# Eight row buffers in place of ten, and four query-weight chunks that stay on the chip

### What does this kernel compute?

```
q = (xt @ w_q).reshape(T, 8, 2, 128)                 # queries, 2048 columns
s = einsum('thpd,hpnd->thpn', q, sub_keys)           # scores against 2 x 128 keys per head
eidx = top 16 of the sums of the two top-16 lists    # 128 picks per token
act = gelu(einsum('cd,ckd->ck', x, u_tab[eidx]))     # u row of every pick
out = einsum('ck,ckd->cd', gates * act, v_tab[eidx]) # v row of every pick
```

### Which lines change?

The number of row buffers falls from ten to eight. The freed two buffers, 4096 columns, hold four chunks of the second layer's query weights: rows 0 to 511 of the first 1024 columns of `w_q`. They are loaded once, by four DMAs ahead of `ple_chain(0)` on SyncE's queue, after waits for `scored` 3 and `gates_done` 4, and both tiles' `ASK` read them in place of ring chunks 0 to 3. `ask0_` has four ring chunks per tile instead of eight. `w_ri` and `asked(0, tt)` keep their addresses, which now lie in the space of the staying chunks, so GpSimd no longer waits for `scored` ahead of pick 8. That pick now waits for a used row, as all later ones do.

```
-ROWS = 10
+ROWS, STAYING = 8, 4
...
-            ("ask0_", 8), ("keys0_", 1), ("ask1_", 8), ("keys1_", 1))),
+            ("ask0_", DT - STAYING), ("keys0_", 1), ("ask1_", 8), ("keys1_", 1))),
...
+        staying = [big[:, ROWS * ROW + c * D:ROWS * ROW + (c + 1) * D] for c in range(STAYING)]
...
+            sync.wait_ge(S["scored"], 3)
+            sync.wait_ge(S["gates_done"], 4)
+            for c in range(STAYING):
+                sync.dma_start(staying[c], w[c * P:(c + 1) * P, 0:SLOT]).then_inc(staying_loaded, 16)
             for q in range(TT):
                 ple_chain(q)
...
-                    for c in range(DT):
-                        load(first[f"ask{z}_{q}"] + c, w[c * P:(c + 1) * P, z * SLOT:(z + 1) * SLOT])
+                    skip = 0 if z else STAYING
+                    for c in range(skip, DT):
+                        load(first[f"ask{z}_{q}"] + c - skip, w[c * P:(c + 1) * P, z * SLOT:(z + 1) * SLOT])
...
-                            w = chunk(first[f"ask{z}_{q}"] + c)
+                            stays = z == 0 and c < STAYING
+                            if stays:
+                                pe.wait_ge(staying_loaded, 16 * STAYING)
+                                w = staying[c]
+                            else:
+                                w = chunk(first[f"ask{z}_{q}"] + c - (0 if z else STAYING))
...
-                            last.then_inc(w_used, 1)
+                            if not stays:
+                                last.then_inc(w_used, 1)
...
-                        used_through(act, f"ask{z}_{q}", 8)
+                        used_through(act, f"ask{z}_{q}", 8 if z else DT - STAYING)
...
                     if k >= ROWS:
                         pool.wait_ge(S["rows_used"], k + 1 - ROWS)
-                    elif k == ROWS - 2:
-                        pool.wait_ge(S["scored"], 3)
```

More of the change, by code:

```diff
@@ L254, in program @@
         keys_loaded, gates_loaded = sem("keys_loaded"), sem("gates_loaded")
-        early_loaded, late_loaded = sem("early_loaded"), sem("late_loaded")
+        early_loaded, late_loaded, staying_loaded = sem("early_loaded"), sem("late_loaded"), sem("staying_loaded")
         rows_loaded = [sem(f"rows_loaded{k}") for k in range(ROWS)]
@@ L309, in program @@
         sq_sums = small[:, 2048:2048 + T]
-        w_ri = big[:, (ROWS - 1) * ROW:ROWS * ROW]
-        CHAIN = ROWS * ROW
+        w_ri = big[:, (ROWS + 1) * ROW:(ROWS + 2) * ROW]
+        CHAIN = (ROWS + 2) * ROW
+        staying = [big[:, ROWS * ROW + c * D:ROWS * ROW + (c + 1) * D] for c in range(STAYING)]
         at = lambda a, n: big[:, CHAIN + a:CHAIN + a + n]
@@ L340, in asked @@
         def asked(z, tt):
-            return scr if z else big[:, (ROWS - 2) * ROW + tt * D:(ROWS - 2) * ROW + (tt + 1) * D]
+            return scr if z else big[:, ROWS * ROW + tt * D:ROWS * ROW + (tt + 1) * D]
         def ask_bank(z, tt):
```

### What does the profiler show before the change?

The page is one execution under the profiler, slowest core; times in us unless marked ns, Lnnn a source line. Parts: engine busy times, 40 slices in busy tenths (PEclk is TensorE's granted clock), DMA queues, the critical chain, the costliest instruction groups (busy, mean ns, idle before and its releaser), DMA issues.

```text
span 2743.6 us, 30448 instructions
## 1 busy us (share of the span) xinstructions
PE 2511.3 (92%) x10712; PEld 1286.4 (47%) x10712; DVE 1372.7 (50%) x3805; ACT 622.5 (23%) x1461; POOL 495.1 (18%) x534
## 2 busy tenths in 40 slices
PE   9899999999999999999987889989899899788786
PEld 6744444444444444996433334436344346333332
DVE  2411222212212213657677775785675775678753
ACT  0300100101001001232222242332332432332212
POOL 1000000000000000003333332332322332333331
PEclk9999999999999999999999999999999999999999
DMA  7689999999999996359999999999999999999995
GB/s 249 261 332 410 429 429 428 428 429 428 429 428 428 428 428 272 124 215 389 419 421 421 421 419 375 419 420 418 420 418 417 405 388 405 398 401 421 421 422 211
DMA packets 135687, 1058.03 MB, mean 386 GB/s; under 512 B 15745, under 2 KB 16169, under 8 KB 45473
## 3 DMA queue, kind: packets, MB, share of 16 engines
q0 software_dynamic: 75104, 540.07, 48.0%
q1 hardware_dynamic: 60480, 516.70, 45.7%
HBM read 1055.64 MB, written 2.63 MB: 386 GB/s over the span
## 4 chain that ended last, share of the span: by engine, by line
PE 56%; DMA 27%; DVE 12%; ACT 3%; issue 2%; POOL 0%; SPq 0%; DVEq 0%; POOLq 0%
PE ps L1187 16%; PE ps L733 15%; DMA big<-in_uv,small 14%; DMA big<-in_w_gate_up 13%; PE ps L887 5%; PE ps L723 4%; DVE big L2092 4%; PE ps L984 2%; PE ps L1140 2%; PE ps L1000 2%; PE ps L769 1%; PE ps L583 1%; PE ps L655 1%; ACT small L1600 1%; PE ps L751 1%
## 5 line engine op out<-in xcount | busy, mean ns | idle before, releaser
L1187 PE MATMUL ps<-big,small 128*128 128x512 f32 x2048 | 986.9, 631 | 188.8 <-ACT small L1600 188.5
L2253 POOL DMA_INDIRECT big<-in_uv,small x512 | 484.5, 946 | 2158.8 <-DVE small L2072 1188.2
L1187 PEld LDWEIGHTS ps<-big,small 128*128 128x128 f32 x2048 | 397.1, 201 | 721.6 <-issue 440.8
L2092 DVE SCALAR_TENSOR_TENSOR big<-big,ps 128x1024 f32<-128x1024 f32 x512 | 611.5, 1216 | 208.2 <-DMA big<-in_uv,small 208.0
L733 PE MATMUL ps<-big 128*64 128x512 f32 x3072 | 701.4, 600 | 11.4 <-DMA big<-in_w_gate_up 7.5
L733 PEld LDWEIGHTS ps<-big 128*64 128x64 f32 x3072 | 205.3, 137 | 397.5 <-issue 356.4
L1600 ACT ACTIVATE small<-con,small 128x128 f32<-128x128 f32 x512 | 177.6, 394 | 315.0 <-DVE small L2121 267.0
L1837 DVE COPY big<-ps 128x512 f32<-128x512 f32 x32 | 22.1, 691 | 417.4 <-PE ps L733 417.4
L1823 DVE TENSOR_TENSOR big<-ps,big 128x256 f32<-128x256 f32 x64 | 27.2, 424 | 284.4 <-PE ps L751 284.4
L1595 ACT ACTIVATE small<-small 128x2 f32<-128x2 f32 x224 | 45.7, 204 | 479.3 <-DVE big L2092 478.9
L887 PEld LDWEIGHTS ps<-hT,ring 128*128 128x128 f32 x1152 | 131.8, 192 | 8.9 <-issue 7.3
(11 more groups left out here) (329 smaller groups left out, 1981.9 us busy)
## 6 DMA issues: line engine op xcount, KB each, us to landing
big<-in_w_gate_up SPq DMA_DIRECT2D x128, 2048.0 KB, 21.0
big<-in_w_down SPq DMA_DIRECT2D x64, 2048.0 KB, 22.4
ring<-in_peer_w_q SPq DMA_DIRECT2D x48, 512.0 KB, 9.9
ring<-in_w_kv SPq DMA_DIRECT2D x22, 512.0 KB, 9.9
ring<-in_w_in SPq DMA_DIRECT2D x16, 512.0 KB, 7.8
ring<-in_a_w_in SPq DMA_DIRECT2D x16, 512.0 KB, 4.7
big<-in_uv,small POOLq DMA_INDIRECT x512, 15.7
ring<-in_ple_w_gate SPq DMA_DIRECT2D x16, 512.0 KB, 9.7
```

Of the source, the lines that this page charges most:

```text
L1187: last = pe.matmul(ps[:, out_bank(f) + z, :], diagonal(k), rows(k)[:, D + z * BANK:D + (z + 1) * BANK], start=(k % PHASE == 0), stop=((k + ...
L2092: ins = dve.scalar_tensor_tensor(r, r, 1.0, tok, op0=ALU.mult, op1=ALU.mult, accum_out=dots[:, k % PICKS:k % PICKS + 1])
L2253: pool.indirect_dma_start(out=rows(k), out_offset=None, in_=io[f"uv{n // UNITS}"], in_offset=bass.IndirectOffsetOnAxis(ap=rows_at[:, at:at ...
```

### How long did it take before?

| | |
|---|---|
| median of three runs | 2747.93 us (2738.9 to 2751.32) |
| profiled execution, its own time | 2745.76 us |
| its span, first to last instruction | 2743.6 us |
| TensorE busy in the span | 92% |
| VectorE, ScalarE, GpSimd busy | 50%, 23%, 18% |
| moved by DMA | 1058 MB, of which 540 MB are rows |

### What did the forecast say?

The second half was taken as one full DMA stream, cut by three stretches where TensorE sets the pace and rows pile up. Bytes 5.0 - 5.0 + 0, buffers 5.0 + 1.0 + 4.3 + 3.0: +13.3 us, 2761 us, range 2748 to 2775.

### What happened to the run time?

Run time went up by 0.57%.

The changed kernel takes 2760.14 us (median of 7 runs, 2753.52 to 2763.73) against 2747.93 us (median of 7, where the table ahead says three, 2738.9 to 2751.32). The ratio is 1.0057 with a 95% interval of 1.0045 to 1.007: slower by 12 to 19 us. The forecast was 2761.

The account below looks back on a forecast made before the run.

Parts of the forecast that it names:

- Staying loads: Four weight loads issued from about 1252 us, where the DMA engines are full to 1660 us: +5.0 us, between 4 and 5.
- Pick 8 waits for a used row: Issued about 1258 to 1260 us instead of 1252.60; seven rows are queued, so the stream does not run dry: 0.
- Full streams: Where DMA is full, rows have 10.9 us to land instead of 16.0, above the 6.5 us floor: 0, up to +2.
- End of the first pile-up: About 1700 us, where TensorE stops setting the pace: two rows less in stock, passed on whole, +5.0 us (3.2 to 5.0).
- 1830 to 2145 us: At 1830 to 1870 us the shortest landing, 9.8 us, falls below the floor by 3: +1.0 us (0 to 3).
- tile 0's saving: Four fewer ring loads from 1876.41 us, in a full stream up to 2145 us: -5.0 us, other end -3.
- Tile 1's saving: Four fewer ring loads from 2284.61 us, where TensorE sets the pace: the freed 5 us becomes hole, 0, other end -2.
- End of the second pile-up: About 2345 us, where TensorE stops setting the pace: 1.7 of two missing rows count, +4.3 us (3.1 to 5.0).
- End of the third: About 2455 us, last stretch not paced by DMA: rows 3.6 us late, some made up, +3.0 us (2.1 to 5.0).
- A: Rival: two rows less in stock cost nothing and saved bytes count in full streams: -5 us, 2743; chance 0.08.
- B: Rival: one or two of the three ends cost nothing, or the landing floor is lower: 0 to +7 us; chance 0.17.
- C: Rival: eight buffers too few elsewhere also, 1710 to 1930 us and long ticks of phases 0 and 3: +25, 2773; chance 0.20.

### Why was the prediction right, point by point?

The time and the sign came out, and the account behind them: a DMA stream with three pile-ups, at whose ends two buffers less are paid for. Its terms, against the steps in the lateness of the changed kernel:

- *Staying loads, +5.0.* Measured +4.7 at pick 126, and +4.0 for such loads alone. Right. They were issued at 1259.53 us, 7 us later than the signal came in the kernel before. The forecast took the small load of L528, issued at 1249.51 us, to stand ahead of the wait; it stands behind it, now L529, and came 12.4 us later. No loss shows from that: the next ring load came at 1348.35 us in place of 1344.39, no later than the added bytes make it.

```profile
1259.53 2.33 SPq L538 DMA_DIRECT2D big<-in_peer_w_q  x4
1261.90 0.43 SPq L529 DMA_DIRECT2D pT<-in_p  x1
1348.35 5.55 SPq L424 DMA_DIRECT2D ring<-in_ple_w_proj  x2
```

- *Pick 8 waits for a used row, 0.* Timeline and window of the kernel after, below: it was issued at 1265.21 us, not at the 1258 to 1260 that I had named, 16 us behind the issue before it. The stream stayed full all the same, 419 GB/s from 1250 to 1275 us. Right in cost, wrong in when.

```profile
1265.21 0.94 POOL L2263 DMA_INDIRECT big<-in_uv,small  x1 [16.07 <-PE ps L1199]
```

```profile
1250.00:1275.00 25.00, 22.09 (x102) 16.53 (x102) 12.52 (x37) 7.02 (x17) 3.75 (x4) 0.81 1.01 419
```

- *Full streams, 0.* Phase 0 shows 3.0 us less stream than before, more than the 2 us of the forecast's far end (417 GB/s on average in place of 420, and 412 in two of its stretches of 50 us, from 1300 and from 1550 us, where the forecast had named no holes). At pick 126 the lateness is no more than the staying loads'; why the hole does not come on top of them is not shown. The forecast's sign of a shorter queue, some 11 us to landing in place of 16.0, can't be read, as the trace after has no time to landing. An estimate from the rows' 8 KB packets in both traces, counted off in order of their ends, 128 to a row, gives a median of 8.8 us from issue to last packet in place of 12.1: shorter, by 3.3 us where the forecast had 5.1.

- *End of the first pile-up, +5.0.* Measured +5.0 (4.3 to 9.3), and +4.4 and +4.7 in the two runs with eight buffers there, against at most +0.7 with ten. Right.
- *1830 to 2145 us, +1.0, and tile 0's saving, -5.0.* Together -3.8 measured (9.3 to 5.5), -4.0 forecast. Apart, the saving is right with -4 to -5. The dip can't be told: +3.0 with eight buffers throughout, +1.5 with eight to pick 300, and -1.1 to +2.1 with ten buffers.
- *Tile 1's saving, 0.* Leaving out tile 1's loads alone gained nothing by the timed runs (-2 to +4 us).
- *End of the second pile-up, +4.3.* This step failed in its size: 2.5 measured, and 2.3 in both other runs. I had let 1.7 of the two missing rows count. Perhaps a part was caught by the last of those rows, which had 12.4 us to land; no run shows it.
- *End of the third, +3.0.* This step failed too, the other way: +5.8 in the changed kernel between picks 404 and 422, +7.3, +4.9 and +3.7 in the others, +5.5 in all where it was the only place. I had let part of it be made up because the stream is only just full behind it. Nothing was made up: from pick 422 to 511 the lateness grows by 0.2 more, and the stream there is full, 417 GB/s, with nothing to make it up with. The 5.8 and 7.3 also lie above the 5.0 that two missing rows could cost by the forecast; the +1.7 that a trace with ten buffers shows there could cover it, and whether something else adds to it stays open. That the two misses nearly cancel, 7.3 forecast for both and 8.3 measured, is luck, and the closeness of 2761 to 2760.14 owes something to it.
- *Not in the sum.* The lateness shrank by 1.4 us from pick 302 to 370, and the tail behind the last pick took 1.5 us longer, through TensorE's clock alone (last section).

The bytes were forecast at 0 net. Eight buffers alone cost 18.7 us and the change 15.6 by the timed runs, and their intervals overlap, so a net gain of the bytes of that size can't be told from none. Of the rivals, A (the stock doesn't matter) falls by the run with eight buffers alone and by the dots' waits, which grow from 208.0 to 235.4 us; B is out, as each of the three ends costs and the total is above its +7, though the second end costs only half of the two rows; C is out by phase 0 ending level and by the 0.2 us from pick 422 to 511. Of its places only the stretch from 1710 to 1930 us lies where the run with eight buffers alone lost more than forecast.

The Trainium skill's rule for a load's time ("DMA: Bandwidth & Descriptors", section "Anatomy of one DMA — SWDGE (gpsimd) path"), 2.0 us and the bytes over 436 GB/s, gave an estimate of +6 for the change. The measured +12 to +19, and 5.4 us for the shortest landing in the trace against 4.4, speak for the longer floor.

### What carries over to other kernels?

In a kernel that is bound by a DMA stream, ask of every buffer what it holds in the stretches where something else sets the pace. Here the stock at their ends was the gain: with two rows less, the first end cost 4.4 to 5.0 us, the second 2.3 to 2.5 and the third 3.7 to 7.3, where the transfer of two rows takes 5.0. The time to landing tells how near the edge a kernel is: take one row's pace off the usual landing time of the stretch for each buffer taken away. Here nine buffers, with 5.6 us left at the first end against a floor of some 6, cost 2 us in all (-2 to +6), and eight, with 2.1 left, cost 19. Bytes saved counted only in a full stretch, and bytes brought in earlier were charged where they were brought in.

### What did the runs show of the hardware?

The first row issue, 1239.2 us from the start in the kernel before, moved by -2.6 to +7.9 us between traces of kernels that are equal up to there. So a change of a few us in the second half is read better from that issue on than from the span.

TensorE's clock made 1.5 us of the tail. The same 32 gate matmuls behind the last pick with their first weight loads, and the windows over their first 3.2 us, in the kernel before and in the kernel after:

```profile
2721.83 13.97 PE L1040 MATMUL ps<-big,xT 128*128 128x512 f32 x32 [1.31 <-ACT xT L1473]
...
2722.34 0.19 PEld L1040 LDWEIGHTS ps<-big,xT 128*128 128x128 f32 x1 [0.24 <-issue]
...
2721.80:2725.00 3.20, 3.17 (x8) 1.53 (x9) 0.16 (x1) 2.51 (x4) 0.00 (x0) 1.00 0.02 5
```

```profile
2734.47 15.48 PE L1046 MATMUL ps<-big,xT 128*128 128x512 f32 x32 [1.31 <-ACT xT L1485]
...
2735.46 0.34 PEld L1046 LDWEIGHTS ps<-big,xT 128*128 128x128 f32 x1 [0.52 <-issue]
...
2734.40:2737.60 3.20, 3.13 (x4) 1.51 (x5) 0.16 (x1) 2.55 (x4) 0.00 (x0) 0.51 0.02 5
```

The granted clock is the number before the last two: 1.00 before, and 0.51 after, the lower of the two clock levels, 1.2 in place of 2.4 GHz. One of the first weight loads takes 0.34 us there in place of 0.19. Both had the same idle time just ahead of them, 1.31 us, so that alone does not decide it. It is no cost of the change: the second trace of the kernel before needs 15.67 us for these matmuls, and the run with eight buffers alone 13.97.
